# Two RMS norms in a row folded into one root, and their sums over features made by a product with a matrix of ones, on Trainium2

## The chip, the core and the metric

The kernel runs on 1 core of one Trainium2 chip. Five engines work side by side, each through its own queue, and signal each other by semaphores: TensorE (PE, its weight loads PEld), VectorE (DVE), ScalarE (ACT), GpSimd (POOL) and SyncE (SP, which here only issues transfers). The metric is the device time of one execution in microseconds (us), lower is better.

## The reference, cut to what matters

A first transformer block ends in an RMS norm over the 1024 features (its final norm). A second block takes the result, and the first thing it does is a second RMS norm, with a gain and a shift from a small conditioning product. Its input is also the residual that is added at its very end.

```python
def rms_norm(x, g):
    x32 = x.astype(jnp.float32)
    y = x32 * lax.rsqrt(jnp.mean(x32 * x32, axis=-1, keepdims=True) + EPS)
    return (y * g.astype(jnp.float32)).astype(x.dtype)
# block 1
    x = x + (jax.nn.silu(h @ w_ffn_gate[l]) * (h @ w_ffn_up[l])) @ w_ffn_down[l]
    return rms_norm(x, final_norm)
# block 2 (rms_norm_2 is the same formula)
    mod = jax.nn.silu(c) @ w_ada + b_ada
    shift, scale, gate = jnp.split(mod, 3, axis=-1)
    h = rms_norm_2(x, norm_g) * (1 + scale[:, None, :]) + shift[:, None, :]
    proj = h @ w_in
    ...
    return x + gate[:, None, :] * mix
```

With m1 the mean of x² and m2 the mean of (x·g_final)², the factor that both norms together put on x·g_final is 1/sqrt(m2 + EPS·(m1 + EPS)). The final norm's own factor, 1/sqrt(m1 + EPS), is needed for the residual alone.

## The kernel before, in words

There are 512 tokens and 1024 features. Activations lie feature-major: a tile is 128 features (partitions) by 512 tokens, so X and H are 8 tiles each. [...]

Each engine's program is one list written out by hand. `step` gives each DVE and ACT instruction a count of its own and has the engine wait for it, so each of them is done before the next begins. TensorE writes PSUM banks in turn: three for projections (`gemm_bank`: a tile called sum or score in the trace), two named turn (`turn_bank`), and O[0] (`sum_bank`, also called sum). A bank is reused when the engine that empties it has signalled.

The place of the change is the seam between the blocks:

- The last of the 8 products of the feed-forward down projection ends on PE. DVE scales it (L2332), adds it into X (L1970), ACT squares it twice (L1432: x², and (g_final·x)²), and DVE adds the squares into two accumulators, SQ[0] and SQ[1] (L1964).
- Beside that PE forms the conditioning sums: 24 products with one column each (L1128, "ada"), the last 8 of them behind the norm's sums.
- `square_sums` (L831): the 128×512 accumulators are the stationary side, in four pieces each, and one column of ones is the moving side: 8 products give, for each token, the sum with the token on the partition, as 128×4 for each norm.
- ACT takes root and mean (L1440, L1441). `rstd` (L1865 to L1870) refines 1/root by one Newton step on 128×4 numbers, for the final norm first. A few more 128×4 instructions make the second mean; ACT takes its root (L1731); `rstd` runs again.
- Now the factor has the token on the partition, but it must multiply tiles with the token along the row. So `diagonal` (L1874) spreads it into a diagonal 128×512 tile, and `spread` (L839) multiplies that by a 128×128 matrix of ones, which gives the factor of each token on all partitions. That is done twice, for block 2 and for the final norm.
- `scale_by_spread` (L1883) makes the 8 tiles of H out of X, the gain and the spread factor in PSUM; ACT adds the shift in place (L1735); PE starts the first projection of block 2 (L719), one H tile after another. It makes four projection tiles (32 pairs of records), then 20 smaller row products with 8 groups of transposes between them (L1142).
- DVE goes on with a copy of the final norm's spread factor into SBUF (L1921, `rstd_final`), the matrices of the state-space part (L1964, 48 instructions of 128×512), a memset (L2507), their last piece ("ssm matrices"), the phases of a rotation, and X times the final norm's factor (L1970, x_sb, 8 tiles). The matrices' inputs come by six transfers (L638 to L641, "ssm") that SP issues once the ada sums are complete.

## Time and profile before

| | us |
|---|---|
| median of 3 runs | 1482.62 (1481.73 to 1485.04) |
| the profiled execution, its time | 1486.74 |
| the same, its span from first to last instruction | 1485.0 |
| PE busy | 1394.3 (94%) |
| DVE busy | 964.5 (65%) |
| ACT busy | 535.0 (36%) |
| mean granted TensorE clock | 0.972 of full |

PE is busy nearly all the time, and the chain of waits that ended last runs over PE for 77% of the span. The 40 slices of the page are 37 us wide each, so the seam between the blocks, some 17 us long, does not stand out in them; it also holds one-column products that count as busy. The profiled execution is 4.1 us above the median of the runs.

### The profile page before, as it was taken

The page shows a single profiled execution, that of the slowest core. Times are in us where ns is not written, and L with a number is a line of the kernel's source. Part 1 is how long each engine was busy: PE and PEld are TensorE (multiplying, and loading weights), DVE is VectorE, ACT ScalarE, POOL GpSimd, SP SyncE. Part 2 cuts the span into 40 slices and gives each one's busy share as a digit, 9 for nine tenths or more (in the row PEclk, how much of TensorE's full clock was granted, in tenths as well). Part 3 has the DMA queues.
Part 4 walks back from the last instruction along what each step waited for, and adds up shares of the span by engine and source line. Part 5 has one row for each costly group of instructions (what it writes and reads, how often), then busy time and mean ns, then how long its engine had stood idle before and what let it go on. Part 6 is the DMA issues. An engine that isn't in the chain of part 4 may idle for free.

```text
span 1485.0 us, 18972 instructions
## 1 busy us (share of the span) xinstructions
PE 1394.3 (94%) x7108; PEld 1087.7 (73%) x7110; DVE 964.5 (65%) x1638; ACT 535.0 (36%) x882; POOL 53.2 (4%) x45
## 2 busy tenths in 40 slices
PE   6889999999997797999999999999999999998889
PEld 5659898876765566888788788888769854575677
DVE  6448688876767556765547655643499667659773
ACT  6348444533225643243323422432223222124421
POOL 0000000000005400000000000000000020000000
PEclk9899999999998899999999999999899999979999
DMA  6203211232211213633334333232422213520001
GB/s 248 72 29 114 72 43 58 82 107 96 74 66 44 79 45 106 216 145 113 114 142 169 143 142 146 85 118 78 137 64 85 84 57 113 180 75 1 1 1 57
DMA packets 40891, 141.05 MB, mean 95 GB/s; under 512 B 13280, under 2 KB 17632, under 8 KB 28768
## 3 DMA queue, kind: packets, MB, share of 16 engines
q1 hardware_dynamic: 35616, 131.05, 25.3%
q10 hardware_dynamic: 5184, 8.78, 1.6%
q8 instruction: 57, 0.93, 0.3%
q14 instruction: 34, 0.28, 0.1%
HBM read 128.94 MB, written 8.39 MB: 92 GB/s over the span
## 4 chain that ended last, share of the span: by engine, by line
PE 77%; DVE 14%; ACT 3%; DMA 3%; issue 2%; DVEq 0%; ACTq 0%; SPq 0%; another core or an unknown queue 0%
PE turn L734 21%; PE score L734 17%; PE score L719 9%; PE sum L734 9%; PE sum L719 5%; DVE ring_r L1964 3%; DMA ring<-wstream 3%; PE turn L963 2%; PE score L1198 2%; PE sum L1316 2%; PE score L872 2%; ACT heads_r L1424 1%; DVE rows L1970 1%; PE turn L856 1%; PE sum L894 1%
## 5 line engine op out<-in xcount | busy, mean ns | idle before, releaser
L1964 DVE TENSOR_TENSOR ring_r<-ring,heads_r 128x1024 fp32r<-128x1024 f32 (+2 forms) x161 | 186.1, 1156 | 191.5 <-ACT heads_r L1424 188.3
L1424 ACT ACTIVATE heads_r<-ring 128x1024 fp32r<-128x1024 f32 (+2 forms) x161 | 161.8, 1005 | 143.4 <-PE turn L734 70.3
L734 PE MATMUL score<-h_sb_r,heads_r 128*128 128x512 f32 x368 | 147.2, 400 | 0.0
L734 PE MATMUL turn<-tiles_r,heads_r 128*128 128x512 f32 x368 | 143.9, 391 | 0.0
L734 PE MATMUL turn<-h_sb_r,heads_r 128*128 128x512 f32 x336 | 131.5, 391 | 4.5 <-DVE work L1970 4.5
L734 PE MATMUL score<-x_sb_r,heads_r 128*128 128x512 f32 x224 | 95.9, 428 | 1.8 <-DVE ring_r L1964 1.8
L734 PE MATMUL score<-x_sb_r,ring_r 128*128 128x512 f32 x224 | 90.8, 405 | 0.0
L734 PEld LDWEIGHTS score<-h_sb_r,heads_r 128*128 128x128 f32 x368 | 71.2, 193 | 12.9 <-DVE tiles_r L1964 0.2
L734 PEld LDWEIGHTS turn<-tiles_r,heads_r 128*128 128x128 f32 x368 | 69.4, 189 | 14.4
L734 PEld LDWEIGHTS turn<-h_sb_r,heads_r 128*128 128x128 f32 x336 | 63.5, 189 | 18.4 <-DVE work L1970 5.0
L734 PE MATMUL turn<-wide_r,heads_r 128*128 128x512 f32 x188 | 73.1, 389 | 0.0
L734 PE MATMUL turn<-wide_r,ring_r 128*128 128x512 f32 x188 | 73.1, 389 | 0.0
L719 PE MATMUL score<-h_sb,ring 128*128 128x512 f32 x160 | 69.8, 593 | 0.1
L734 PE MATMUL sum<-h_sb_r,heads_r 128*128 128x512 f32 x176 | 69.8, 396 | 0.0
L734 PE MATMUL turn<-h_sb_r,ring_r 128*128 128x512 f32 x160 | 62.8, 393 | 0.0
L1816 ACT ACTIVATE tiles<-score,stat 128x128 f32<-128x128 f32 (+3 forms) x64 | 33.8, 528 | 74.3 <-issue 63.4
L719 PEld LDWEIGHTS score<-h_sb,ring 128*128 128x128 f32 x160 | 30.2, 190 | 38.0 <-issue 36.3
L2799 POOL TENSOR_TENSOR stat<-stat,cst 128x4 f32<-128x4 f32 (+3 forms) x9 | 15.9, 1763 | 1099.5 <-DVE stat L1967 1099.4
L1703 ACT ACTIVATE work<-work 128x512 f32<-128x512 f32 x22 | 13.9, 632 | 109.7 <-DVE work L1964 109.7
L734 PEld LDWEIGHTS score<-x_sb_r,heads_r 128*128 128x128 f32 x224 | 43.8, 196 | 13.0 <-issue 5.7
L734 PEld LDWEIGHTS score<-x_sb_r,ring_r 128*128 128x128 f32 x224 | 44.1, 197 | 10.0
L734 PE MATMUL sum<-x_sb_r,heads_r 128*128 128x512 f32 x112 | 48.1, 429 | 2.2 <-DVE ring_r L1964 2.2
(459 smaller groups left out, 3095.0 us busy)
## 6 DMA issues: line engine op xcount, KB each, us to landing
ring<-wstream SPq DMA_DIRECT2D x91, 1024.0 KB, 4.9
ring<-wstream SPq DMA_DIRECT2D x16, 704.0 KB, 4.5
ring<-gated SPq DMA_DIRECT2D x6, 1024.0 KB, 7.1
gated<-tiles ACTq DMA_DIRECT2D x18, 256.0 KB, 2.0
ring<-wstream SPq DMA_DIRECT2D x4, 840.0 KB, 4.7
x_sb<-xT SPq DMA_DIRECT2D x4, 512.0 KB, 7.8
x_sb<-xT ACTq DMA_DIRECT2D x1, 2048.0 KB, 8.0
ring<-wstream SPq DMA_DIRECT2D x3, 512.0 KB, 3.7
```

The lines of the kernel that those rows point to most:

```text
L719: mm = pe.matmul(out, l, r, start=(i == 0), stop=(i == len(pairs) - 1))
L734: return pe.matmul(out, a, w, **k) if moving else pe.matmul(out, w, a, **k)
L856: mm = pe.transpose(b[0:src.shape[1], dst:dst + r], src, ident[0:r, 0:r])
L872: mm = pe.matmul(b[:, 0:cols], l, r, start=(j == 0), stop=False)
L894: mm = pe.matmul(O[0][:, h * width:(h + 1) * width], probsT[:, (i - 2) % 2 * T + j * P:(i - 2) % 2 * T + (j + 1) * P], value(h, j), start= ...
L963: mm = pe.matmul(b[:, j * P:(j + 1) * P], l, r, start=True, stop=True)
L1198: mm = pe.matmul(b[0:2 * NCMP, 0:256], CB[kv][:, 8 * i + l, :], w[:, l, :], start=(i + l == 0), stop=(8 * i + l == 31))
L1316: mm = pe.matmul(OUT[g][:, h % 4 * P:h % 4 * P + P], PROBT(i)[:, j * P:(j + 1) * P], R2[:, j, at_v:at_v + P], start=(j == 0), stop=(j == n))
L1424: step(act.activation(head_piece(p), chunk(name)[:, c:c + cols], ACT.Identity), f"head {p}")
L1816: step(act.activation(PROB(i)[:, 0:cols], PAIR_OF(p)[:, i % 2 * T:i % 2 * T + cols], ACT.Exp, bias=stat[:, 8 + i % 4:9 + i % 4], scale=1.0 ...
L1964: step(dve.tensor_tensor(out, a, b, op), name)
L2799: step(pool.tensor_tensor(v, v, half.broadcast_to([P, n]), ALU.pow), f"rstd {name}")
```

## The change

Three things change.

1. The two norms ahead of block 2 become one root. DVE forms SQ[2] = EPS·SQ[0] + SQ[1] on whole 128×512 tiles ("summed block2"); PE makes the sum over features as one product with the matrix of ones as the stationary side and SQ[2] as the moving side, which gives the sum of each token on all partitions at once; ACT takes the root of that 128×512 tile with a bias of EPS² (`EPS2`). `rstd_tile` then does the reciprocal and the Newton step on 128×512 elements where `rstd` did it on 128×4. The two diagonals and the two spreads are gone.
2. The final norm's own factor is formed in the same way, but its product is put behind the first four projection tiles on PE, its root behind their four drains on ACT, and its `rstd_tile` behind the state-space matrices on DVE (ahead of the memset).
3. SP's ssm transfers no longer wait for the squares' sums, only for ada. `SQ` is laid out anew: SQ[0] moves to `work`, since it is read later now.

```diff
-    SQ = [part(wide, (8 + z) * T, T) for z in range(2)] + [part(work, z * T, T) for z in (6, 7, 2, 3)]
+    SQ = [part(work, 6 * T, T), part(wide, 9 * T, T), part(wide, 8 * T, T)] + [part(work, z * T, T) for z in (7, 2, 3)]
...
-                    sp.wait_ge(gemm_full, at("full sums final"))
                     sp.wait_ge(turn_full, at("full ada"))
...
             for i in range(24):
                 if i == 16:
-                    square_sums("final", SQ[0:2], "summed final")
+                    sums_b = sum_bank()
+                    pe.wait_ge(dve_step, at("summed block2"))
+                    pe.matmul(sums_b[:, :], ones, SQ[2], start=True, stop=True).then_inc(sum_full, 1)
+                    up(sum_full, "full sums block2")
                 mm = pe.matmul(b[:, i:i + 1], ADA[:, i * P:(i + 1) * P], ones[:, 0:1], start=True, stop=True)
             mm.then_inc(turn_full, 1)
             up(turn_full, "full ada")
-            spread("block2", 0)
-            spread("final", 1)
-
...
             run(first, 4)
+            b = turn_bank()
+            pe.matmul(b[:, :], ones, SQ[0], start=True, stop=True).then_inc(turn_full, 1)
+            up(turn_full, "full sums final")
...
-            sums_out("final", 2 * NT)
-            act.wait_ge(dve_step, at("mean block2"))
-            step(act.activation(ROOT2, MEAN2, ACT.Sqrt), "root block2")
+            step(act.activation(SC["c"][:, 0:1], con("misc")[:, 1:2], ACT.Sqrt))
+            act.wait_ge(sum_full, at("full sums block2"))
+            step(act.activation(RSTD2, O[0][:, :], ACT.Sqrt, bias=EPS2, scale=1.0 / D), "root block2")
...
             for _ in range(4):
                 next(units)
+            act.wait_ge(turn_full, at("full sums final"))
+            step(act.activation(RSTD_FINAL, U[(at("full sums final") - 1) % 2][:, :], ACT.Sqrt, bias=con("misc")[:, 1:2], scale=1.0 / D), "root final")
...
-            rstd(MEAN[:, 0:NT], ROOT)
-            tt(MEAN2, ROOT, ROOT, ALU.mult)
-            ts(MEAN[:, NT:2 * NT], MEAN[:, NT:2 * NT], EPS, None, ALU.subtract)
-            tt(MEAN2, MEAN2, MEAN[:, NT:2 * NT], ALU.mult)
-            ts(MEAN2, MEAN2, EPS, None, ALU.add, name="mean block2")
+            step(dve.memset(EPS2, EPS * EPS))
+            stt(SQ[2], SQ[0], EPS, SQ[1], ALU.mult, ALU.add, "summed block2")
+            def rstd_tile(root, z, sums, eps, done):
+                step(dve.reciprocal(root, root))
+                tt(z, root, root, ALU.mult)
+                stt(z, sums, D * eps, z, ALU.add, ALU.mult, None, done)
+                ts(z, z, -0.5 / D, 1.5, ALU.mult, ALU.add)
+                tt(root, root, z, ALU.mult)
             dve.wait_ge(act_step, at("root block2"))
-            rstd(MEAN2, ROOT2)
-            tt(ROOT2, ROOT2, ROOT, ALU.mult)
-            diagonal("block2", ROOT2, 0)
+            rstd_tile(RSTD2, SQ[5], O[0][:, :], EPS * EPS, sum_done)
...
-            diagonal("final", ROOT, 1)
-            scale_by_spread("block2", lambda k: GAIN2[:, k:k + 1], H, "scaled")
-            rstd_final = part(wide, 4816, T)
-            take_turn(None, rstd_final)
+            for k in range(KD):
+                stt(H[:, k, :], X[:, k, :], GAIN2[:, k:k + 1], RSTD2, ALU.mult, ALU.mult, f"scaled block2 {k}")
...
             for a in range(4):
                 next_out_weights(a)
+            m = turned[0]
+            turned[0] += 1
+            dve.wait_ge(act_step, at("root final"))
+            rstd_tile(RSTD_FINAL, SSM("t1"), U[m % 2][:, :], EPS, turn_done)
             step(dve.memset(TOEP, 0.0))
```

PE at the seam, before (-) and after (+). `turn<-cst,rows` are the ada sums, `score<-cst,wide` the sums of the squares, `turn<-work,cst` the two spreads, `h_sb,ring` the first projection.

```order
-L1128 MATMUL turn<-cst,rows 128x1 [waits dve_step,turn_done]
-L1128 MATMUL turn<-cst,rows 128x1 x15
-L831 MATMUL score<-cst,wide 128x1 [waits dve_step,gemm_done]
-L831 MATMUL score<-cst,wide 128x1 x7
-L1128 MATMUL turn<-cst,rows 128x1 x8
-L839 MATMUL turn<-work,cst 128x512 [waits dve_step,turn_done] x2
+L1131 MATMUL turn<-cst,rows 128x1 [waits dve_step,turn_done]
+L1131 MATMUL turn<-cst,rows 128x1 x15
+L1129 MATMUL sum<-wide,cst 128x512 [waits dve_step,sum_done]
+L1131 MATMUL turn<-cst,rows 128x1 x8
 L719 MATMUL score<-h_sb,ring 128x512 [waits act_step,gemm_done,slot3_in]
 L719 MATMUL score<-h_sb,ring 128x512 [waits act_step] x7
```

Eight one-column products and two spreads make way for one product of 512 columns, and nothing stands any longer between the last ada sums and the first projection. The final norm's product (L1138) now follows the fourth projection tile on PE, ahead of the first row product; in the kernel after:

```order
L719 MATMUL score<-h_sb,ring 128x512 x7
L1138 MATMUL turn<-work,cst 128x512 [waits turn_done]
L719 MATMUL score<-ring,h_sb 128x210 [waits gemm_done,slot1_in,dve_step]
L719 MATMUL score<-ring,h_sb 128x210 x7
L1145 MATMUL sum<-cst,tiles 128x128 [waits gemm_done]
```

DVE at the seam in the kernel before, from the second norm's reciprocal to the first tile of H. `stat` holds 128×4 numbers.

```order
L1865 RECIPROCAL stat<-stat 128x4 [waits act_step,dve_step]
L1867 TENSOR_TENSOR stat<-stat 128x4 [waits dve_step]
L1868 TENSOR_TENSOR stat<-stat 128x4 [waits dve_step]
L1869 TENSOR_SCALAR stat<-stat 128x4 [waits dve_step]
L1870 TENSOR_TENSOR stat<-stat 128x4 [waits dve_step]
L1964 TENSOR_TENSOR stat<-stat 128x4 [waits dve_step]
L1874 TENSOR_TENSOR work<-cst,stat 128x512 [waits dve_step]
L2493 TENSOR_TENSOR stat<-turn,sml 128x24 [waits turn_full,dve_step]
L1970 SCALAR_TENSOR_TENSOR stat<-stat,sml 128x8 [waits turn_done]
L1964 TENSOR_TENSOR stat<-stat,sml 128x8 [waits dve_step]
L1883 SCALAR_TENSOR_TENSOR h_sb<-x_sb,stat,turn 128x512 [waits turn_full,dve_step]
```

The same place in the kernel after, from the end of the squares on:

```order
L2484 MEMSET stat 128x1 [waits dve_step]
L1975 SCALAR_TENSOR_TENSOR wide<-work,wide 128x512 [waits dve_step]
L2489 RECIPROCAL work<-work 128x512 [waits act_step,dve_step]
L1969 TENSOR_TENSOR work<-work 128x512 [waits dve_step]
L1975 SCALAR_TENSOR_TENSOR work<-sum,work 128x512 [waits dve_step]
L1972 TENSOR_SCALAR work<-work 128x512 [waits sum_done]
L1969 TENSOR_TENSOR work<-work 128x512 [waits dve_step]
L2500 TENSOR_TENSOR stat<-turn,sml 128x24 [waits turn_full,dve_step]
L1975 SCALAR_TENSOR_TENSOR stat<-stat,sml 128x8 [waits turn_done]
L1969 TENSOR_TENSOR stat<-stat,sml 128x8 [waits dve_step]
L1975 SCALAR_TENSOR_TENSOR h_sb<-x_sb,stat,work 128x512 [waits dve_step] x8
```

Fifteen instructions of 128×4 and two diagonals have gone, six instructions of 128×512 have come, and the three small ones of the conditioning (L2500 and the two behind it) now stand between the factor and the first tile of H.

## Rows read from the trace of the kernel before

**Rows 1.** Page, busy time: engine, us (share) xinstructions.
```profile
PE 1394.3 (94%) x7108; PEld 1087.7 (73%) x7110; DVE 964.5 (65%) x1638; ACT 535.0 (36%) x882; POOL 53.2 (4%) x45
```

**Rows 2.** Chain that ended last, at the seam: start us, us, what.
```profile
1059.82 3.56 PE score L831 x16
...
1063.45 0.27 ACT stat L1440
...
1068.37 2.06 PE turn L839 x2
...
1070.53 0.76 DVE h_sb L1883
...
1071.39 0.73 ACT h_sb L1735
...
1072.26 7.15 PE score L719 x16
1079.41 6.87 PE sum L719 x16
1086.28 13.73 PE score L719 x32
```

**Rows 3.** Timeline from the seam on: start us, us, engine, line, tiles.
```profile
1056.80 2.87 DVE L1964 TENSOR_TENSOR wide<-wide,work 128x512 f32<-128x512 f32 x4
...
1063.22 3.55 PE L1128 MATMUL turn<-cst,rows 128*128 128x1 f32 x16
...
1068.26 0.18 DVE L2493 TENSOR_TENSOR stat<-turn,sml 128x24 f32<-128x24 f32 x1
...
1070.61 1.68 SPq L639 DMA_DIRECT2D heads<-ssm  x1
```

**Rows 4.** The three sizes of reciprocal, by line: duration ns min/median/max.
```profile
L1865 DVE RECIPROCAL stat<-stat x4: 178/178/179, 28.6 to 1066.3; 128x4 f32<-128x4 f32 x4
...
L2392 DVE RECIPROCAL stat<-stat x1: 253/253/253, 840.5 to 840.5; 128x16 f32<-128x16 f32 x1
...
L2686 DVE RECIPROCAL stat<-stat x1: 352/352/352, 1353.2 to 1353.2; 128x32 f32<-128x32 f32 x1
```

**Rows 5.** Groups by form, other 512-column instructions: busy us, mean ns, idle.
```profile
L1970 DVE SCALAR_TENSOR_TENSOR work<-work 128x512 f32<-128x512 f32 x22 | 15.2, 692 | 0.8
...
L1967 DVE TENSOR_SCALAR heads<-rows 128x512 f32<-128x512 f32 x4 | 1.7, 427 | 0.1
...
L1393 ACT ACTIVATE h_sb<-sum,stat 128x512 f32<-128x512 f32 x2 | 1.4, 687 | 3.2 <-PE sum L719 3.2
```

**Rows 6.** Stretches: PE, PEld, DVE, ACT, POOL busy, then PEclk, DMA, GB/s.
```profile
69.00:70.00 1.00, 0.81 (x2) 0.49 (x2) 0.97 (x2) 0.52 (x2) 0.00 (x0) 0.50 0.00 0
...
75.00:76.00 1.00, 1.00 (x4) 0.36 (x5) 0.00 (x0) 0.00 (x0) 0.00 (x0) 0.67 0.00 0
...
1058.00:1059.00 1.00, 0.71 (x7) 0.62 (x6) 0.93 (x3) 0.98 (x2) 0.00 (x0) 0.85 1.02 390
...
1072.00:1073.00 1.00, 0.86 (x3) 0.39 (x3) 0.93 (x3) 0.88 (x3) 0.00 (x0) 0.82 0.86 136
...
1312.00:1332.00 20.00, 19.07 (x88) 16.29 (x86) 8.92 (x27) 3.60 (x15) 0.69 (x1) 0.51 0.00 1
```

**Rows 7.** Timeline, DVE behind the seam and PE where it needs it.
```profile
1077.65 0.69 DVE L1964 TENSOR_TENSOR rows<-tiles,stat 128x512 f32<-128x512 f32 x1
...
1112.97 1.76 DVE L2507 MEMSET toep<- 128x2048 f32 x1 [0.49 <-DVE heads L1964]
1114.77 0.69 DVE L1964 TENSOR_TENSOR prow<-cst,sml 128x512 f32<-128x512 f32 x1
...
1128.02 0.41 PE L1156 MATMUL score<-rows,cst 128*32 128x128 f32 x2
...
1130.44 0.69 DVE L1964 TENSOR_TENSOR heads<-turn,work 128x512 f32<-128x512 f32 x1 [1.03 <-ACT work L1764]
...
1169.06 0.69 DVE L1964 TENSOR_TENSOR heads<-turn,work 128x512 f32<-128x512 f32 x1 [6.02 <-ACT work L1764]
```

More of the change, by code:

```diff
@@ L547, in two_blocks_kernel @@
         ("dt", "turn", "hi", "lo", "rho", "t", "u", "s", "c", "h", "x", "y", "den", "kr", "ki", "v"))}
-    MEAN, ROOT, MEAN2, ROOT2 = SC["dt"][:, 0:8], SC["rho"][:, 0:4], SC["u"][:, 0:4], SC["s"][:, 0:4]
+    MEAN, ROOT = SC["dt"][:, 0:8], SC["rho"][:, 0:4]
+    EPS2, RSTD2, RSTD_FINAL = stat[:, 61:62], part(work, 4 * T, T), part(wide, 4816, T)
     def sem(name):
@@ L2478, in _ @@
             add_to_x(lambda j: 0.5, "final", before=4, squared=squares_final, scaled=ROOT_FFN)
-            dve.wait_ge(act_step, at("root final"))
-            dve.wait_ge(gemm_done, at("mean final"))
-            rstd(MEAN[:, 0:NT], ROOT)
-            tt(MEAN2, ROOT, ROOT, ALU.mult)
-            ts(MEAN[:, NT:2 * NT], MEAN[:, NT:2 * NT], EPS, None, ALU.subtract)
-            tt(MEAN2, MEAN2, MEAN[:, NT:2 * NT], ALU.mult)
-            ts(MEAN2, MEAN2, EPS, None, ALU.add, name="mean block2")
+            step(dve.memset(EPS2, EPS * EPS))
[6 more added lines that the diff above has]
+                tt(root, root, z, ALU.mult)
             dve.wait_ge(act_step, at("root block2"))
-            rstd(MEAN2, ROOT2)
-            tt(ROOT2, ROOT2, ROOT, ALU.mult)
-            diagonal("block2", ROOT2, 0)
+            rstd_tile(RSTD2, SQ[5], O[0][:, :], EPS * EPS, sum_done)
             m = turned[0]
@@ L2524, in _ @@
             for k in range(KD):
-                stt(X[:, k, :], X[:, k, :], sm("g_final")[:, k:k + 1], rstd_final, ALU.mult, ALU.mult)
+                stt(X[:, k, :], X[:, k, :], sm("g_final")[:, k:k + 1], RSTD_FINAL, ALU.mult, ALU.mult)
             for b in range(4):
```

## The prediction

> **What bounds the kernel now.** I read the page first: PE is busy for 94% of the span [rows 1], so time is won or lost where PE waits or runs slowly. Then the chain of waits from 1055 us on, which shows where that is at the seam [rows 2]: the reader is to see PE's sums of the squares at 1059.82, small ACT and DVE pieces, the spread at 1068.37, the first H tile on DVE at 1070.53 and on ACT at 1071.39, and the first projection at 1072.26. From there on the chain is PE without a gap (7.15, 6.87 and 13.73 us: four projection tiles). So the start of the first projection is the quantity to work out, then PE's rate after it, then whatever the change inserts into PE's list. The timeline says what the other engines do meanwhile [rows 3], the stretches what clock PE has [rows 6].
>
> The last of DVE's additions of squares starts its group of four at 1056.80 and ends at 1056.80 + 2.87 = 1059.67 [rows 3]. Both kernels are alike up to there, so I count from 1059.67. Before: 1072.26 − 1059.67 = 12.6 us to the first projection.
>
> **The path after the change, to the first projection.** DVE, ACT and PE hand over in some 0.1 us (PE 0.14), and DVE's own step costs 0.03 to 0.04 beside the duration; these gaps are in each sum.
> - DVE: memset of one column (0.1 with its gap) and the weighted sum of 128×512, 0.69 [rows 5]: done at 1060.48.
> - PE: one fp32 product of 512 columns. Its nearest row is the spread, the same shape and the same matrix of ones: 2.06 us at half clock [rows 2]. The clock has fallen by then: it was 0.85 in 1058 to 1059, a mean that puts the fall at 1058.7, while PE ran one-column products [rows 6], and PE does the same up to there after the change. 1060.62 to 1062.68. At full clock two records take 0.86 (a sixteenth of 6.87, twice) plus 0.17 to drain, 1.03; that is the other end.
> - ACT: root from PSUM with a bias pointer, 128×512: as the 0.687 of h_sb<-sum,stat [rows 5]. Done 1063.47. The table of the root is loaded beforehand in both kernels.
> - DVE: the reciprocal of 128×512. The trace has none so wide. It has three sizes [rows 4]: 4 elements 0.178, 16 elements 0.253, 32 elements 0.352 us. The slopes are 6.25 and 6.19 ns for each element: a reciprocal does not go at the 1.35 ns of the others (692 ns by 512). 0.153 + 512 × 6.2 ns = 3.33 us. The lower end is 0.69, if long rows went like every other instruction; three points on one line speak against it, and I take 3.33.
> - DVE, the Newton step: 0.69 + 0.69 + 0.43 + 0.69 [rows 5] = 2.50, with gaps 2.63. Done at 1069.52.
> - DVE: the modulation and the gain, 0.18 [rows 3] and two of 0.17. Before, they lay beside the spread on PE; that cover is gone, 0.63 on the path. PE has the eight remaining ada sums done in time: 3.55 us [rows 3] from 1062.4 on is 1066.
> - DVE scales H tile 0: 0.75. ACT 0.72. PE starts at 1071.9.
>
> That is 12.2 us against 12.6: **0.4 us earlier**. What goes is 3.56 + 2.06 on PE, the two roots with their hand-overs and fifteen 128×4 instructions of some 0.17; the long reciprocal and the long Newton step take nearly all of it back.
>
> On that reciprocal the Trainium skill (VectorE: DVE Perf Modes, the walkthrough of the pipe's modes) says the pipe divides iteratively, with a repeat count of 8. At the 0.96 GHz of its hardware table (Trainium Kernel Development and Optimization, NeuronCore Architecture) that would be an estimated 8.3 ns for each element, 4.4 us for 512, and the total below would be 1.1 us more. The trace agrees that the cost is several times that of other operations, at 6.2 ns; no row is as wide as 512.
>
> **PE's rate after the start.** Before, the two spreads, useless as work, keep PE on 512-column products from 1068.37 on, at half clock, and the clock comes back in the very stretch in which the projection starts: the mean is 0.82 in 1072 to 1073, so it rose at 1072.35, and the projection ran at full clock (the 7.15 of the first tile is 0.28 over the 6.87 of the second because DVE and ACT deliver an H tile only every 0.78). After the change PE is idle from 1066 to 1071.9, and the projection itself has to do what the spreads did. At half clock it needs 0.86 us for each record instead of 0.43. If the clock rises after the 4.0 us that it took before (1068.37 to 1072.35), half of them is lost: **+2.0**; the 0.28 is not paid, since the H tiles are ahead then: **−0.3**. Other returns bound it: from 69.2 to 75.7 us it took 6.5 us [rows 6], a loss of 3.2; if it cost nothing, the clock would have to be up already, for which no row speaks.
>
> The Trainium skill (TensorE: Matmul & The Clock Gate, Part 1) says that the throttled clock is the default and that activity releases it. By that rule the removed spreads were paid work and warm-up at once, which speaks against this change; the trace agrees in order (dense products first, full clock 4.0 us later).
>
> **What is inserted.** The product for the final norm stands behind the fourth projection tile on PE, with full clock: two records of 0.43, **+0.86**. Its drain and root on ACT (0.69) lie in ACT's idle time: ACT drains each tile in about 1.1 us while PE takes 6.87 for it.
>
> **DVE behind the seam.** Before, the matrices start at 1077.65 and the memset at 1112.97 [rows 7]. After: H tile 0 at 1070.2, eight tiles at 0.78, matrices from 1076.4, 34.8 us long, to 1111.2; the ssm transfers start some 0.7 earlier and the fourth was issued at 1070.61 before [rows 3], so they hold nobody. Then the final norm's reciprocal and Newton step, 3.33 + 2.63 = 5.96, to 1117.2: the memset is 4.2 us later. "ssm matrices", done at 1114.77 + 0.72 before, then comes at 1119.7; PE needs it at 1128.02, shifted by 2.2 to 1130.2: ten us of cover. The first state loop then starts 3.2 later (1.03 of the 4.2 was a wait for ACT [rows 7]), one us behind PE's shift; at 1169.06 DVE waits 6.02 for ACT, which swallows it. Price nothing; if that cover were gone it would be 1 us.
>
> SP: the six ssm transfers lose one wait and go with the end of ada, 0.7 earlier; the next ring load waits for the first projection chunk in both kernels and moves with PE.
>
> **Sum.** −0.4 + 2.0 − 0.3 + 0.86 = **+2.2 us**, on the profiled execution's span of 1485.0 (time 1486.74). That execution lies 4.1 above the median of the runs; I add the difference to the median: 1482.62 + 2.2 = **1484.8 us**, 0.15% more. A measurement of this kernel can tell some 0.2%, 3.0 us, from no change.
>
> **Rivals.**
> - *Slower, the cold start is longer.* One mechanism: the clock returns during the first projection as late as from 69.2 on, 6.5 us. The price is 3.25 instead of 2.0, in sum +3.4, 1486.0. It decides from 5.6 us of half clock on, where the sum passes 3.0. For it: the only case as dense as this with a late return; against it: the last return at the same place took 4.0. Chance 0.15.
> - *Slower, the reciprocal is dearer for long rows.* At 7.8 ns for each element the sum passes 3.0; at 8.3 ns (one element in eight DVE steps) it is +3.3, 1485.9. For it: nothing here is wider than 32; against it: three points on a line. Chance 0.08. The Trainium skill's repeat count named above would have this case.
> - *The clock is not lost at the seam.* The product runs at full clock (−1.0) and the projection starts warm (−2.0), and pays the 0.3 again: 2.2 − 2.7 = −0.5, 1482.1, no change. Chance 0.08; against it stands PE's idle stretch of six us.
> - *The reciprocal goes at the others' rate.* −2.64: the sum is −0.4, 1482.2, no change. Chance 0.05.
> - *Faster, or slower, by the clock far behind the seam.* From 1312 to 1332 us PE ran at 0.51 [rows 6], with 19.1 us busy. At full clock those products take half; DVE's 8.9 of work in it sets a floor, so up to 9 us are at stake, less where DVE's hand-overs hold PE. The profiled execution was 4.1 above the median, and the runs span 3.3, so this may fall either way in single runs. A shift of two us could lift it: 1479 to 1482. Chance of faster 0.12, and 0.04 for worse than now.
>
> The forecast itself has 0.48. **How the numbers follow.** Slower by over 0.2%: 0.15 + 0.08 + 0.04 from the rivals, less a third of the first two for medians that fall short of the bound: 0.20, and 0.07 out of the forecast's own upper edge, 0.27. Faster: 0.12. Within: 0.61. The range takes the two slower rivals with a margin of one for the median, 1487.5, and below the cases without change and half of the clock's gift, 1481.0.
>
> **What would show it.** Right: a reciprocal of 128×512 near 3.3 us; the sum product near 2.1 us; the first projection at 12.2 us after the last addition; two or more stretches of 0.50 in its first four us, its first tile near 8.9 us long instead of 7.15; an 0.86 piece of PE turn behind the fourth tile; the memset about 4 us later and no new wait of PE for DVE up to 1220. Wrong: a reciprocal under 1 us or over 4; full clock at the projection's start; PE waiting for "ssm matrices" or for a turn bank; a difference of over 3 us behind 1130, which this sum knows nothing of.

## The result: 0.38% slower, and the profile after

The changed kernel took 1489.51 us in the median of 22 runs (1482.17 to 1494.11). The kernel before, in 22 runs on the same chips, took 1482.55 (1479.24 to 1487.50). The ratio, which goes by all runs and not by the medians alone, is **1.0038, 95% interval [1.0027, 1.0050]**, some 5.6 us. The medians themselves lie 7.0 us apart, because the changed kernel's runs fall in two groups (below). The forecast of 1484.8 with 1481.0 to 1487.5 is missed: slower, as its sign said, but by more than twice the sum of 2.2 us.

The profiled execution has a span of 1488.5 us (before 1485.0) and a time of 1490.28 (before 1486.74). The page's first part, as in [rows 1]:

```profile
PE 1393.7 (94%) x7094; PEld 1086.7 (73%) x7094; DVE 972.0 (65%) x1631; ACT 535.5 (36%) x881; POOL 53.2 (4%) x45
```

PE has 14 instructions fewer and the same busy time; DVE has 7 fewer and is busy 7.5 us longer. The page shows no loss. It lies in what PE's microseconds are made of.

**The seam.** The chain of waits of the changed kernel, beside [rows 2] (start us, us, what):

```profile
1059.07 0.70 DVE wide L1975
1059.90 2.06 PE sum L1129 x2
1062.05 0.69 ACT work L1734
1062.84 3.36 DVE work L2489
1066.22 0.70 DVE work L1969
...
1069.48 0.76 DVE h_sb L1975
1070.35 0.73 ACT h_sb L1738
1071.21 16.32 PE score L719 x32
1087.53 6.87 PE sum L719 x16
1094.40 6.87 PE score L719 x16
1101.26 0.86 PE turn L1138 x2
1102.12 2.85 PE score L719 x16
```

What stands ahead of the seam ended 0.76 us earlier in this execution, so distances are to be compared and not start times. Each step takes about what the prediction gave it: the sum product 2.06, the root 0.69, the reciprocal 3.36, H tile 0, ACT, the projection. The first two tiles take 16.32 us; at the 6.87 of the third they would be 13.7. Behind the fourth stands the late product, 0.86. The new reciprocals by line (ns min/median/max), beside [rows 4]:

```profile
L2489 DVE RECIPROCAL work<-work x1: 3353/3353/3353, 1062.8 to 1062.8; 128x512 f32<-128x512 f32 x1
L2489 DVE RECIPROCAL wide<-wide x1: 3353/3353/3353, 1110.6 to 1110.6; 128x512 f32<-128x512 f32 x1
```

3.353 us where 3.33 was extrapolated. The clock, as in [rows 6] (busy us of PE, PEld, DVE, ACT, POOL, then PEclk, DMA, GB/s):

```profile
1071.00:1072.00 1.00, 0.79 (x1) 0.50 (x2) 0.93 (x3) 0.87 (x3) 0.00 (x0) 0.50 0.84 133
...
1075.00:1076.00 1.00, 1.00 (x2) 0.43 (x2) 0.97 (x2) 0.87 (x3) 0.00 (x0) 0.53 0.50 180
1076.00:1077.00 1.00, 1.00 (x3) 0.38 (x2) 0.97 (x2) 0.58 (x1) 0.00 (x0) 1.00 0.05 18
```

PE starts at 1071.21 at 0.50, and the clock is back at about 1075.95, after 4.7 us of projection; the forecast had 4.0.

**A wait 150 us later.** The chain around PE's wait for the Gelu, the kernel before:

```profile
1218.24 1.28 ACT L1768
1219.54 0.61 ACT tiles L1768
1220.19 0.49 PE sum L1185 x2
1220.67 0.22 PE sum L1186 x2
1220.90 0.22 PE sum L1187 x2
...
1223.13 13.74 PE score L719 x32
```

and the changed one:

```profile
1220.35 1.28 ACT L1771
...
1222.29 0.49 PE sum L1188 x2
1222.78 0.38 PE sum L1189 x2
1223.16 0.43 PE sum L1190 x2
1223.58 0.43 PE sum L1188 x2
```

The wait itself stands in the two timelines, before and after:

```profile
1220.19 0.49 PE L1185 MATMUL sum<-tiles,toep 128*128 128x128 f32 x2 [2.03 <-ACT tiles L1768]
```

```profile
1222.29 0.49 PE L1188 MATMUL sum<-tiles,toep 128*128 128x128 f32 x2 [2.02 <-ACT tiles L1771]
```

The wait is the same: ACT's 1.28 and 0.60, then y (the products that follow it on PE). But a pair of y products takes 0.22 before and 0.43 after. The clock in both, first before, then after:

```profile
1219.00:1220.00 1.00, 0.00 (x0) 0.00 (x0) 0.22 (x2) 0.99 (x2) 1.00 (x1) 1.00 0.00 0
...
1221.00:1222.00 1.00, 1.00 (x12) 1.00 (x11) 0.00 (x0) 0.00 (x0) 0.98 (x1) 1.00 0.00 0
```

```profile
1221.00:1222.00 1.00, 0.00 (x0) 0.00 (x0) 0.31 (x2) 0.99 (x2) 1.00 (x1) 1.00 0.00 0
1222.00:1223.00 1.00, 0.71 (x5) 0.71 (x6) 0.00 (x0) 0.24 (x1) 1.00 (x1) 0.86 0.00 0
1223.00:1224.00 1.00, 1.00 (x6) 1.00 (x6) 0.00 (x0) 0.00 (x0) 1.00 (x1) 0.50 0.06 16
...
1226.00:1227.00 1.00, 1.00 (x8) 0.90 (x8) 0.97 (x2) 0.04 (x1) 1.00 (x1) 0.94 0.00 0
```

PE waits two us in both kernels. Only in the changed one does the clock fall, at about 1222.7, 0.4 us after PE has come out of the wait, and it stays down for 3.4 us.

**The account.** I cut each trace at points that all kernels share: DVE's last scaling ahead of the squares (t0), the first projection matmul, the first row product, the first of the transposed products behind them (U, 16 records `turn<-tiles`), the first product of the output's compress step (`score<-ring,heads`), the end of the span. The pieces are differences of starts in the timelines, in us; the fourth contains the wait for the Gelu.

| kernel | t0 to projection | four tiles | row products | U to compress | rest | t0 to end |
|---|---|---|---|---|---|---|
| before | 16.91 | 27.59 | 26.29 | 144.99 | 213.87 | 429.65 |
| changed | 16.62 | 30.75 | 26.29 | 146.61 | 213.64 | 433.91 |

So the profiled executions differ by −0.29 at the start, +3.16 in the tiles (0.86 of it the late product), +1.62 at the Gelu and −0.23 in the rest: +4.3. Their spans differ by 3.5, since t0 itself came 0.76 us earlier in the changed one. The runs differ by 5.6.

DVE behind the seam does nearly as forecast. Counted from t0, the memset of the Toeplitz tile starts at 62.5 us (1117.10) where it started at 57.6 before: 4.9 later for a forecast of 4.2. No wait of PE comes of it: from 1100 to 1280 the only wait of PE in the changed kernel's trace is the one for the Gelu.

```profile
1110.62 3.35 DVE L2489 RECIPROCAL wide<-wide 128x512 f32<-128x512 f32 x1
...
1117.10 1.76 DVE L2516 MEMSET toep<- 128x2048 f32 x1 [0.49 <-DVE wide L1969]
```

**One execution is a poor witness here.** The 22 runs of the changed kernel fall in two groups by their granted clock: eight at 0.974 to 0.978 took 1482.2 to 1486.5 us, fourteen at 0.968 to 0.971 took 1489.1 to 1494.1, on average 7.2 us more. Over the 194 runs of the changed kernel and of all variants below, time and clock are correlated at −0.93, with a slope of about 1.2 us for each 0.001 of clock. The changed kernel's mean clock is 0.9720 over its runs, that of before 0.975 in the runs beside the variants. Taking the gap between 0.971 and 0.974 as the line between the groups, this is how many runs lie at 0.971 or below:

| kernel | runs at 0.971 or below |
|---|---|
| before | 12 of 128 |
| changed | 14 of 22 |
| no reciprocal; narrow norm; wide root alone; moved spread | 5, 4, 3 and 7 of 12 |
| tripled late product | 4 of 6 |
| changed, with the seam warmed; with the Gelu wait filled | 1 of 11; 0 of 12 |
| before, with the Gelu wait filled | 0 of 11 |
| with the Gelu wait filled: moved spread; tripled product; no reciprocal; changed and warmed | 3, 3, 0 and 0 of 12 |
| narrow norm with the early product: alone; filled; filled with two more products | 1, 1 and 1 of 12 |

So most of the price, an estimated 3.9 of 5.6 us (14/22 less 12/128, times 7.2), is that the changed kernel's executions land more often in the group of low clock. What puts one there is not shown, and it is more than the fall in the Gelu wait. The groups' mean clocks are 0.006 apart, by estimate 18 us more at half clock (0.006 of 1485, doubled), of which the wait's fall is 3.4. The profiled executions of the moved spread and of the kernel without the reciprocal have that fall at a mean clock of 0.975; that of the tripled product lacks it and has 0.969. The code ahead of t0 is the same in all kernels, and yet it is at half clock for 34 to 48 us in the seventeen profiles and t0 comes at 1049.28 to 1056.49.

### The profile page after: what moved, and what is told of

The parts are those of the page before. It is cut to its first block, busy times and chain, and to the rows that moved or that the text cites. A ratio compares the mean times of both kernels' runs of the same rounds, so it can differ in the third digit from the quotient of the medians.

```text
span 1488.5 us, 18929 instructions
## 1 busy us (share of the span) xinstructions
PE 1393.7 (94%) x7094; PEld 1086.7 (73%) x7094; DVE 972.0 (65%) x1631; ACT 535.5 (36%) x881; POOL 53.2 (4%) x45
## 4 chain that ended last, share of the span: by engine, by line
PE 76%; DVE 15%; ACT 3%; DMA 3%; issue 2%; DVEq 0%; ACTq 0%; SPq 0%
PE turn L734 21%; PE score L734 17%; PE score L719 10%; PE sum L734 9%; PE sum L719 4%; DVE ring_r L1969 3%; DMA ring<-wstream 3%; PE turn L963 2%; PE score L872 2%; PE sum L1319 2%; ACT heads_r L1427 1%; DVE rows L1975 1%; DVE stat L2751 1%; PE turn L856 1%; DVE work L1969 1%
## 5 line engine op out<-in xcount | busy, mean ns | idle before, releaser
L1396 ACT ACTIVATE tiles<-score 128x512 f32<-128x512 f32 x41 | 25.9, 632 | 70.1 <-PE score L719 50.2
```

The costliest lines, as they stand in the source:

```text
L1396: step(act.activation(out, b, func, bias=bias, scale=scale), name, gemm_done)
```

## The experiments

Each kernel was timed beside the kernel before on the same chip, and its ratio is to that; it ran 12 times unless another number stands there. Where a text or table gives a profile's pieces, they are those of the account above.

**The seam's cold start, and the reciprocal.** Three dummy products in front of the projection, while PE would wait for H:

```
  up(turn_full, "full ada")
+ pe.wait_ge(gemm_done, tally.count["gemm_full"])
+ for _ in range(3):
+     pe.matmul(G[tally.count["gemm_full"] % 3], ones, SQ[0], start=True, stop=True)
  first = feature_units("proj2", ...)
```

> The changed kernel with three more products of the matrix of ones with SQ[0] (512 columns, into a bank that the first projection overwrites) between the last ada sum and the first projection, nothing else. Theory A (what the change costs is at the seam: a cold start of the first projection): the first projection starts where it did in the changed kernel, 12.3 us after the last addition of squares, but at full clock; 2.0 us come back and 0.3 are paid again, so +1.1 of the +2.8 us at the seam remains, ratio to before 1.0007. Theory B (most of the loss lies behind the seam, in waits that the clock falls in, wherever they land): the seam gains the same 1.7, and the ratio stays above 1.002, with half-clock stretches at 1222 and from 1314 on as in the changed kernel. Rival C (the clock does not come back by this): the first tile takes 8.9 us as before.

Measured: 1484.18 us, **1.0009 [0.9997, 1.0021]** (11 runs). The timeline of it (start, us, engine, line):

```profile
1059.71 4.84 PE L1136 MATMUL score<-work,cst 128*128 128x512 f32 x6
1065.91 4.53 PE L719 MATMUL score<-h_sb,ring 128*128 128x512 f32 x10 [1.35 <-ACT h_sb L1741]
```

and its stretches:

```profile
1062.00:1063.00 1.00, 1.00 (x2) 0.34 (x1) 0.93 (x3) 0.00 (x0) 0.00 (x0) 0.50 0.67 111
...
1064.00:1065.00 1.00, 0.56 (x2) 0.00 (x0) 0.93 (x3) 0.00 (x0) 0.00 (x0) 1.00 0.86 136
1065.00:1066.00 1.00, 0.09 (x1) 0.12 (x2) 0.96 (x2) 0.89 (x2) 0.00 (x0) 1.00 0.92 147
```

The dummies take the half clock, the projection starts at full, and the tiles take 28.40 instead of 30.75. That is 2.35 us; the ratio fell by 4.3 us. The ratio is near A's 1.0007, with B's 1.002 at the end of its interval. But A takes the seam for the whole loss, and more came back than the seam gives: in this profile the wait for the Gelu is at full clock too (144.99).

Without block 2's long reciprocal, which leaves block 2's factor wrong:

```
- step(dve.reciprocal(root, root))
+ if root is not RSTD2:
+     step(dve.reciprocal(root, root))
```

> The changed kernel without the 128x512 reciprocal of the block 2 norm (the factor is then not the right one; everything else is computed as before). Theory A: the first projection starts 3.36 + 0.03 us earlier, 8.9 us after the last addition, and is cold for as long or somewhat longer; the seam is then 0.6 us shorter than in the kernel before, ratio 0.9996 to 1.000. Theory B: the same at the seam, and the ratio follows the half-clock stretches behind it, anywhere from 0.997 to 1.003. Rival C (the reciprocal was hidden): no change to the changed kernel's 1.0038.

Measured: 1486.24 us, **1.0027 [1.0015, 1.0040]** (12 runs). The projection starts 3.37 us earlier (13.25 from t0), the tiles are as cold as in the changed kernel (30.77 for 30.75), and the Gelu piece is 146.61, so the wrong values show in no piece. A path shortened by 3.4 us gave 1.6 by the ratios, with intervals that overlap. Theory A (0.9996 to 1.000) fell; B's wide band holds it and was hard to miss.

**The parts of the change apart.** The block's norm as one root, but with tokens on partitions (four one-column products, a 128×4 Newton step, one diagonal and one spread), the final norm as in the changed kernel:

```
- pe.matmul(sums_b[:, :], ones, SQ[2], start=True, stop=True).then_inc(sum_full, 1)
+ square_sums("block2", [SQ[2]], "summed block2")
  ...
  up(turn_full, "full ada")
+ spread("block2", 0)
  ...
- rstd_tile(RSTD2, SQ[5], O[0][:, :], EPS * EPS, sum_done)
+ rstd(MEAN[:, 0:NT], ROOT)
+ diagonal("block2", ROOT, 0)
```

> The one root for both norms is kept, but with the token on the partition as in the kernel before: four one-column products of SQ[2], root and mean of 128x4, Newton step on 128x4, one diagonal, one spread. The final norm stays as in the changed kernel (product behind the fourth tile, wide root and reciprocal). Sum from the two traces, after the last addition of squares: 0.8 for SQ[2], 1.8 four products at half clock, 0.6 ACT, 1.0 Newton, 0.7 diagonal, 2.2 spread, 1.8 first H tile: 9.2 us against 12.6 before and 12.3 in the changed kernel. Theory A: minus 3.4 at the start, up to 1.7 lost to the half clock, 0.86 for the late product: minus 1.0, ratio 0.9993. Theory B: the same at the seam, the ratio anywhere from 0.996 to 1.003 by the stretches behind it.

Measured: 1482.62 us, **1.0012 [0.9995, 1.0029]**: start 14.34, tiles 29.85, Gelu 144.99. A's 0.9993 lies just outside. Up to the row products the profile is 0.3 us shorter than before (44.19 for 44.50); the runs show no gain.

The same, with the final norm's product moved from behind the fourth tile to right behind that spread:

```
  spread("block2", 0)
+ b = turn_bank()
+ pe.matmul(b[:, :], ones, SQ[0], start=True, stop=True).then_inc(turn_full, 1)
  ...
  run(first, 4)
- b = turn_bank()
- pe.matmul(b[:, :], ones, SQ[0], start=True, stop=True).then_inc(turn_full, 1)
```

> As narrow, but the final norm's product stands right behind the spread of block 2, where PE waits for the first H tile. Theory A: its 0.86 us go from the path and PE's clock comes back with or before the projection: minus 2 us against the kernel before, ratio 0.9987. Theory B: as A at the seam, the ratio by the stretches behind it, 0.995 to 1.002. Rival C (the product holds the projection up): 1.7 us at half clock do not fit into the wait of 1.8, and the gain over narrow is under 0.3.

Measured: 1482.68 us, **0.9994 [0.9982, 1.0005]**: start 14.34, tiles 27.54. The product is done while PE waits for H anyway, and it warms the projection; the tiles are 2.3 us shorter for moving it, 0.86 of it the product itself. Rival C (under 0.3) fell. A's 0.9987 lies inside the interval, and so does 1.

The changed kernel with its final product moved in the same way, so that only the wide root is left of the change:

```
  up(turn_full, "full ada")
+ b = turn_bank()
+ pe.matmul(b[:, :], ones, SQ[0], start=True, stop=True).then_inc(turn_full, 1)
  ...
  run(first, 4)
- (the same two lines)
```

> The changed kernel with the final norm's product right behind the last ada sum, where PE is idle, in place of behind the fourth projection tile: one root for both norms and the wide root alone, nothing late. The product, 1.7 us at half clock, ends some four us ahead of the first projection. Theory: the 0.86 us go from the path; the projection's start stays at 16.6 us from the last scaling, and it is still cold, since PE idles four us ahead of it; two stretches of the seam 16.6 + 29.9, plus 2.0 to before, and the loss behind it as in the changed kernel or less: ratio 1.002 to 1.003. Rival (the single product is enough to bring the clock back): 16.6 + 27.8, ratio 0.9999.

Measured: 1485.09 us, **1.0014 [1.0000, 1.0029]**: start 16.64, tiles 29.62, Gelu 146.62. The single product, four us ahead of the projection, did not bring the clock back: the rival's 27.8 fell.

And the kernel before with its final spread behind the fourth tile, the other part alone:

```
  spread("block2", 0)
- spread("final", 1)
  ...
  run(first, 4)
+ spread("final", 1)
  ...
- rstd_final = part(wide, 4816, T)
- take_turn(None, rstd_final)
  dve.wait_ge(ssm_in, 64)
  ...
+ rstd_final = part(wide, 4816, T)
+ take_turn(None, rstd_final)
  step(dve.memset(TOEP, 0.0))
```

The copy of that spread on DVE, 0.69 us long, moves along, behind the matrices.

> The kernel before with one part of the change alone: the final norm's spread (the same product of ones and diagonal) stands behind the fourth projection tile instead of right behind the spread of block 2, and its copy on DVE behind the matrices. The work is the same. Theory A: the 0.86 us that lay in PE's wait at the seam come onto the path, and PE has 1.7 us of dense products less ahead of the projection, so the clock comes back up to 1.7 us later, 0.9 us of work: together plus 0.9 to 1.8, ratio 1.0006 to 1.0012. Rival (its place does not matter, since PE is idle there anyway): 0.86 alone or nothing.

Measured: 1487.50 us, **1.0036 [1.0022, 1.0049]**, well over the 1.0012 expected. Its start is that of before (16.90), its tiles take 30.33, and its Gelu piece 146.61. Moving one product of some two us at half clock, which lay in a wait, costs as much as the whole change, as near as the runs can tell. The clock of this kernel at the two places:

```profile
1073.00:1074.00 1.00, 1.00 (x2) 0.39 (x2) 0.93 (x3) 0.88 (x3) 0.00 (x0) 0.50 1.23 194
...
1075.00:1076.00 1.00, 1.00 (x3) 0.46 (x2) 0.96 (x2) 0.94 (x2) 0.00 (x0) 0.69 0.82 207
...
1222.00:1223.00 1.00, 0.61 (x3) 0.61 (x4) 0.00 (x0) 0.34 (x1) 1.00 (x1) 0.69 0.00 0
1223.00:1224.00 1.00, 1.00 (x6) 1.00 (x6) 0.00 (x0) 0.00 (x0) 1.00 (x1) 0.50 0.00 0
```

The same two losses, a cold projection start and a fall in the Gelu wait, without any of the new norm.

**The wait for the Gelu.** Two dummy products in it, ahead of y for i = 3, in the changed kernel, and as a control in the kernel before:

```
  b = O[0]
+ if i == 3:
+     pe.wait_ge(turn_done, tally.count["turn_full"])
+     for _ in range(2):
+         pe.matmul(U[...][:, :], ones, H[:, 0, :], start=True, stop=True)
  pe.wait_ge(*((y_done, i) ...))
```

> The changed kernel with two more products of 512 columns (ones with an H tile, into a free turn bank) where PE waits 2.0 us for ScalarE's Gelu of the third y, some 150 us behind the seam; nothing at the seam is touched. Theory B (part of the loss is the clock that falls in this wait, in most runs of the changed kernel and not in those of the kernel before): the two products take 1.7 of the 2.0 us that PE waits anyway; the stretch from the first transposed product to the first compress product is 145.0 us again instead of 146.6, and the ratio to before falls from 1.0038 to about 1.002. Theory A (the seam alone costs): ratio unchanged at 1.0038, or worse by up to 0.0003.

> The kernel before with the two products of 512 columns in the Gelu wait, as in fill. Control for it. Theory B (the clock falls in that wait in most runs of the changed kernel, seldom in the kernel before): little to win here, 0.9990 to 1.0005. Rival E (it falls there in the kernel before as often, and fill gained 0.4% for a reason that has nothing to do with the change): 0.996 to 0.997.

Measured: the changed kernel 1483.08 us, **0.9997 [0.9981, 1.0012]**; the kernel before 1483.01, **0.9998 [0.9987, 1.0009]**. The cover takes away all that the change cost, more than twice the drop that theory B gave it (to about 1.002), and A (1.0038) fell. In the kernel before, whose profile has no fall in this wait, it is worth nothing, and rival E fell. In the filled kernel's timeline the wait is 0.30 instead of two us, and y goes at full rate:

```profile
1215.90 1.88 PE L1184 MATMUL turn<-h_sb,cst 128*128 128x512 f32 x4
1218.09 0.49 PE L1192 MATMUL sum<-tiles,toep 128*128 128x128 f32 x2 [0.30 <-ACT tiles L1775]
1218.42 0.39 PE L1193 MATMUL sum<-work,rows 128*128 128x127 f32 x2
```

Yet it won 6 us by the ratio (1.0038 less 0.9997), and the wait explains 1.6. Its profile has the cold tiles still (30.60), a rest of only 207.96, and its t0 at 1050.53, 4.06 earlier than the changed kernel's. So this execution was also quicker ahead of the seam, in code that no edit touches, and behind 1270, in the output stage; [rows 6] show the same stretch there. Of the stage's 20 us from 1312 on, the changed kernel has:

```profile
1312.00:1322.00 10.00, 7.98 (x42) 6.32 (x42) 5.58 (x21) 3.73 (x13) 0.70 (x1) 0.64 0.24 96
1322.00:1332.00 10.00, 9.31 (x45) 8.51 (x44) 3.46 (x11) 2.05 (x8) 0.00 (x0) 0.50 0.01 2
```

and the filled one:

```profile
1312.00:1322.00 10.00, 8.44 (x71) 7.05 (x71) 6.39 (x19) 2.04 (x8) 0.00 (x0) 1.00 0.01 2
1322.00:1332.00 10.00, 9.33 (x67) 6.26 (x66) 9.38 (x19) 4.45 (x13) 0.00 (x0) 1.00 0.01 2
```

138 matmuls in the same 20 us where the other made 87; cut at the same distance from t0 (1307.94 to 1327.94) it is 143. This is one execution of twelve. But the rest goes from 207.96 to 217.7 over the profiles of this study, with kernels that are alike there, so it is the largest thing that a profile shows and the least tied to the edit. Whether the cover has anything to do with it is not shown.

The part that moved the final spread, with the same cover:

> final_late with the two products in the Gelu wait. final_late measured 1.0036, and its seam is 2.7 us longer than in the kernel before (27.59 to 30.33). Theory B: the Gelu wait's 1.6 us and what follows from it come back: ratio 1.001 to 1.002. Rival A: unchanged, 1.0036.

Measured: 1484.97 us, **1.0015 [1.0000, 1.0030]**, down from 1.0036, as theory B said. The two intervals overlap, so this alone is weak evidence.

**Is it plain time?** The late product made three times in place of once, 1.72 us of PE more:

```
+ pe.matmul(b[:, :], ones, SQ[0], start=True, stop=True)
+ pe.matmul(b[:, :], ones, SQ[0], start=True, stop=True)
  pe.matmul(b[:, :], ones, SQ[0], start=True, stop=True).then_inc(turn_full, 1)
```

> The changed kernel with the late product for the final norm made three times over: 1.72 us more on PE at full clock, behind the fourth projection tile. Theory B with position: where a wait lies against the clock's own beat decides whether the clock falls in it, and a cold start makes all runs fall into step there; 1.7 us more work then moves the Gelu wait out of its bad place, and the ratio stays at 1.0038 or falls under it, although there is more work. Rival D (a plain sum): 1.7 us more, ratio 1.0050.

Measured: 1489.86 us, **1.0047 [1.0031, 1.0062]** (6 runs). This is near the plain sum (1.0038 + 1.7 us = 1.0050) and above what the idea of a lucky or unlucky position of the wait had allowed (1.0038 or less), though the interval still holds 1.0038. But in its one profile PE comes out of the wait at full clock:

```profile
1223.00:1224.00 1.00, 0.06 (x1) 0.06 (x1) 0.01 (x1) 0.88 (x2) 1.00 (x1) 1.00 0.00 0
```

Whether the others had lost it there was tried next, together with the two questions left from above.

> The changed kernel with the late product made three times instead of once (two more of 0.86 us, unused) and two dummy products in the wait for the Gelu. Theory A (the wait's fall was there in most runs of the tripled kernel, its one profile being an exception): 0.9997 of the filled kernel plus 1.7 us is 1.0009 (1.0002 to 1.0018), down from 1.0047. Rival B (the fall was absent, and the tripled kernel was slow for another reason, the late products themselves or the tail): the cover brings nothing, over 1.0035.

> The changed kernel without the 128x512 reciprocal of block 2's factor (which leaves the factor wrong) and with the two dummy products in the wait for the Gelu. Theory A (the reciprocal's 3.35 us are on the path, and their loss was hidden by the falls of the clock): 0.9997 less 3.4 us is 0.9974 (0.9966 to 0.9984). Rival B (what is saved at the seam is given back behind it whatever the wait does): within 0.0008 of the filled kernel, 0.9989 or more.

> The changed kernel with both covers: three dummy products of 512 columns between the last ada sum and the first projection, and two in TensorE's wait for the Gelu. The extra products' results are not used. Theory A (two separate losses): the profiles put the seam's cold start at 2.3 us (tiles 30.75 against 28.40 us with the warm-up) and the fall in the wait at 1.6 us. Filling the wait alone gave 0.9997; less another 2.3 us that is 0.9981 (0.9974 to 0.9990). Rival B (one state of the whole run, which either cover ends): nothing more is won than by one cover, 0.9997, over 0.9990.

Measured, against the kernel before at 1482.82:

| kernel | us | ratio | without the cover |
|---|---|---|---|
| tripled late product, filled | 1487.93 | 1.0028 [1.0013, 1.0044] | 1.0047 |
| no reciprocal, filled | 1479.28 | 0.9973 [0.9959, 0.9988] | 1.0027 |
| warmed and filled | 1484.24 | 1.0002 [0.9986, 1.0018] | 1.0009 |

*Without the reciprocal* the cover brings 8 us by the ratios, and the kernel then lies 3.6 us under the filled one: this is theory A's 0.9974, and B (0.9989 or more) fell, if narrowly. The 3.6 us agree with the reciprocal's 3.35, so it is on the path; each ratio is good to some 2 us, so neither the 3.6 nor the 1.6 seen without the cover is exact. *Both covers together* bring no more than one: theory A's 0.9981 lies under the interval, only the upper end of its range (0.9990) inside; B's 0.9997 stands. Its profile agrees piece by piece with the kernel before: tiles 28.40, Gelu 144.99, rest 213.65, from t0 to the end 429.95 against 429.65. *The tripled product* with the cover is 2.8 us better than without, with overlapping intervals, and still 4.6 us over the filled kernel, where its two extra products are 1.7. Its median fits neither theory; its interval touches both ranges, and nothing follows from it.

**The narrow norm with the cover.** The narrow norm with the early final product and the cover, and the same with two dummy products among the first sixteen ada columns, where the clock falls first:

```
+ if i in (8, 16):
+     if i == 8:
+         pe.wait_ge(gemm_done, dense)
+     pe.matmul(G[(dense + 1) % 3], ones, cst[:, 0:T], start=True, stop=True)
```

> The kernel narrow_early with the two products in the Gelu wait as in fill. Its seam is 2.6 us shorter than in the kernel before up to the row products (two anchors: 14.34 + 27.54 against 16.91 + 27.59). Theory: the seam's gain shows once the waits behind it are covered, ratio 0.9982. Rival (the two products are of no use here, because the clock did not fall in the Gelu wait of narrow_early's profile): as narrow_early, 0.9994.

> narrow_fill with two more products of 512 columns (ones with constants, into a free bank) among the first 16 ada columns, where PE waits for the squares: PE then holds its clock through the seam. From narrow_fill's trace: sums of squares 1.84 to 1.0, spread 2.05 to 1.0 and no longer held by the last ada sums (0.8), first projection at full clock. Theory: the start comes 2 us earlier than its 14.33, the four tiles take 27.6; against the kernel before minus 4.5, ratio 0.997. Rival (the clock falls all the same while the ada columns run): as narrow_fill, 0.9988, or later by 0.5 us if the two products hold up the sums.

Measured: **0.9988 [0.9976, 1.0001]** (1480.89 us) and **0.9987 [0.9973, 1.0000]** (1479.50 us). The second did not hold the clock, as its rival had it: its spread still takes 1.93 us in the chain, as it does in the first, and its start is 14.60 instead of 14.33. The chain of the second:

```profile
1058.06 3.41 PE turn L1133 x16
1061.47 1.93 PE turn L839 x2
...
1065.24 7.11 PE score L719 x16
```

Both ratios lie a little over 0.1% under 1, and neither interval is clear of it: they are not shown to be faster than before. Of their forecasts, 0.9982 lies inside the first interval and 0.997 outside the second.

## Why the prediction was wrong

**Right: the path to the projection.** The step "12.2 us against 12.6: 0.4 us earlier" measured 0.29. The reciprocal, the disputed term, is 3.353 us for 3.33. The line through 4, 16 and 32 elements held at 512. The Trainium skill (VectorE: DVE Perf Modes, the walkthrough) gives a repeat count of 8; the estimate of 8.3 ns for each element made from it is refuted by 3353 ns / 512 = 6.5.

**Right in kind, small in size: "PE's rate after the start".** Forecast +2.0 − 0.3 = 1.7, for 4.0 us of half clock. The profile has 4.7, and the four tiles are 3.16 longer with the late product, which is +2.3 without it. The −0.3 was a misreading: of the first tile's 7.15 us in [rows 2] some 0.16 is the last product's drain. From start to start the four tiles took 27.59 before, only 0.11 over four times 6.87, so no more than 0.1 could come back. The late product at +0.86 is exact. So the seam as a whole measured +2.87 for the +2.2 of the sum. Had it all been that, the kernel would have been 0.19% slower. Behind it the forecast moved the memset by 4.2 us and left out the 0.49 that DVE waits ahead of it in [rows 7]; it cost nothing.

**The step that failed: the end of the sum.** The prediction let everything behind the fourth tile shift unchanged, a term of nothing. The measured 5.6 us are 3.4 over its sum: 0.7 in the seam, 1.4 behind it in the profile (1.6 at the Gelu less 0.2 in the rest), and some 1.4 that lie in no piece of the two profiles. The 1.6 us are a fall of the clock in another wait, for the Gelu at 1222. The rival on the clock far behind the seam had 0.04 for worse, and looked at 1312 to 1332. The prediction's own sign of being wrong, over 3 us behind 1130, did not show in the profile (+1.4). The cover in the Gelu wait brings the changed kernel from 1.0038 to 0.9997 and the kernel without the reciprocal from 1.0027 to 0.9973, both clear of noise, the moved spread from 1.0036 to 1.0015, less surely, and the kernel before nowhere (0.9998). So it is shown that the loss is gone when PE has work in this wait, and that the wait itself did not grow; two us of it cost nothing before. A warm start of the projection takes away nearly as much (1.0009), and its profile has no fall in the wait either.

**Which part of the change did it.** The price was put on the removal of two spreads and a late product together. Moving the final product alone costs 1.0036, the wide root alone 1.0014, whose interval just reaches 1. Their sum would be 1.0050, the upper end of the changed kernel's interval, so whether they add or overlap is left open. Both start the projection cold. Of the nine profiled kernels without the cover, four show the fall in the Gelu wait (changed, no reciprocal, moved spread, wide root alone), all with tiles of 29.6 us or more; the three with a warm start (before, warmed, narrow with the early product) don't. Two cold ones don't either (narrow norm at 29.85, tripled product at 32.46).

**What stays open.** How a start at half clock at 1071 and a wait at 1222 hang together, with full clock in between, and why a cover of either brings back more than its own piece: the filled kernel keeps the cold tiles (30.60), 2.3 us by the profile, and yet measures 0.9997. Two causes could do it: the position of the wait against something that the trace does not show, or the state of the whole execution. The tripled product was to move the position; its 1.0047, and 1.0028 with the cover, decide nothing. That both covers bring no more than one speaks against separate losses, and so do the changed kernel's runs at low clock: 14 of 22 without a cover, 1 of 11 and 0 of 12 with one, 0 of 12 with both. Open too is why the output stage is at half clock for 6.8 us in the filled kernel's profile and for 23.9 in those of before and of the changed kernel (summed from stretches of one us); that stage moves a profile by up to 10 us, and the code ahead of t0, which no edit touches, by up to 7. Where the filled kernel's remaining 4 us came from was not separated from either.

## What to carry to other kernels

A product that seems useless in a wait in front of a dense stage may be its warm-up. Before moving or removing one, look at PEclk in the stage behind it, and put work there that is needed anyway: here the final norm's product in front of the projection (0.9994) instead of behind it (1.0012). The runs alone do not part these two, the tiles do, by 2.3 us. When a sum of steps is near what the runs can tell apart, look for waits of two us or more anywhere behind the edit; the one of 2.0 us here was a place where the clock fell in some kernels' profiles, and one execution won't say how often. Compare the granted clocks of all runs, not the two profiles alone. Take a cover as the experiment: two dummy products in the suspected wait say whether it matters (1.0038 to 0.9997, and 0.9998 for the kernel before). They don't say that the whole gain lies in it: here the profile gives the wait 1.6 of 6 us.

## What the runs showed of the hardware

- A DVE reciprocal of 128×512 took 3353 ns, on the line of the smaller ones in [rows 4], about five times the 692 ns of a scalar_tensor_tensor of that size. From 32 to 512 elements it is 6.25 ns for each further one.
- After a wait of PE of 2.02 us between dense stretches the granted clock went from 1.0 to 0.5 in the changed kernel's profile, 0.4 us after PE had resumed, and did not in that of the kernel before at the same wait of 2.03.
- The Trainium skill (TensorE: Matmul & The Clock Gate, Part 1) says that throttled is the default and that activity releases it, and that the same kernel's count of cold matmuls varies from run to run. The trace agrees with the first: in the warmed kernel the projection starts at 1.00 after 4.84 us of dummies. On the second there is one trace of each kernel, and the runs agree in kind: one kernel's mean granted clock goes from 0.968 to 0.978. The same part of the Trainium skill puts the ramp's penalty below 1% of a typical kernel span. That is true here (2.3 of 1485 us), and it is more than the change's 0.3 us at the start of the projection.
- The 194 runs of the changed kernel and the variants spread from 1475 to 1494 us, and a run's mean granted clock (0.968 to 0.983) goes with its time at a correlation of −0.93.
